# Eight modulation blocks in the recurrence, weight buffers by use, and a fourth convolution buffer

## The chip, the cores and the metric

The kernel runs on all 8 cores of one Trainium2 chip. Every core executes the same program on its own share of the requests (two context sequences of 256 tokens and one latent sequence of 1024 tokens, 1536 tokens in all) with the same weights; the cores exchange nothing. The metric is the device time in microseconds of the slowest core.

## What is computed

Two layers over 1536 tokens of width 1024. Cut to what matters, with `c` the conditioning vector of each of the two request kinds:

```
shift, scale, gate = split(silu(c) @ ada_w + ada_b)     # six blocks of 512 columns: 0,1 shift; 2,3 scale; 4,5 gate
h = x * (1 + scale) + shift
layer 0:  proj = h @ w_in
          A: bidirectional state-space scan (short conv of width 4, chunks of 128 tokens, two directions), RMS norm, gate z
          B: u = val * sigmoid(glu);  u = conv31(u);  u = silu(layer_norm(u)) * silu(gate_b)
          y = concat(A, B) @ w_out;   x = layer_norm(ALPHA * x + gate * y)
layer 1:  chunked spatial gating of v, times u, times silu(gate_c);  y = ... @ w_out;  the same closing norm
```

Outputs are both token sets and the final scan states. Each layer has six modulation blocks, `ada(L, blk)`. Layer 0's blocks 0 to 3 are needed before anything else. Its gate blocks 4 and 5 are first used after layer 0's output product, and layer 1's six blocks (shift and scale folded into `opsc[1]` and `shb1`, and its gate) at the end of layer 0 or later.

## The kernel before, in words

Five instruction streams are written out by hand, one per engine: `tensor` (PE), `scalar` (ACT), `vector` (DVE), `gpsimd` (POOL) and `sync` (SP). Each runs its list in order and waits on counted semaphores; `of(name)` is the count at which the named event has happened, and `up(name)` announces it. A wait holds up everything behind it on its engine.

**Stages.** (1) Start: x is loaded, positions are added (DVE L1019, L1020), x is transposed (PE L382) to `hT`, and the first two of eight channel tiles of branch B are projected (L394). (2) The convolution part, `for ct in range(10)`: branch tiles 2 to 7 are projected, DVE forms the gated product (L1106), SP takes it through HBM (`uD`, L1621 and L1625) into the layout of the width-31 convolution, which PE does as matmuls (`convolve`, L418) two tiles behind, against tap matrices that POOL builds (`taps`, L1415, eight instructions for each ct, two buffers). DVE adds the bias (L1135), SP stores the result to `cD`, ACT prepares sums, and PE accumulates them (`sums`, L429 and L431). In between, at the end of the loop body, come the tables of the scan on DVE (L1048 to L1095) and, for ct 2 to 8, one modulation block each (`ada(*ADA[ct - 2])` on PE and on DVE). (3) The recurrence, `for n in range(-13, 52)`, with a = n // 12 + 1 and st = n % 12: in step (a, st) PE does the projections and short convolutions of head group a (`raw` L496, `conv4` L507 and L510, `tokens` L521, `gate_z` L529), while the chunks of group a-1 are scanned (L539 to L588). Group 0's twelve steps (a = 0) have no chunks. In them the layer norm of branch B is finished: DVE scales tile ct (`branch_scale(st - 1)`, L1177), POOL adds the shifts (`branch_add`, L1422), ACT takes the silu (`branch_silu(st - 3)`, L805 and L806, one buffer `sil`), DVE multiplies with the gate (`branch_gate(st - 4)`, L1185), SP stores the result to `ltD` and reloads the buffer of that tile with a later tile from `cD` (L1676). (4) Output product of layer 0, layer 1's products (L660, L680), the gating loop (L713), the last norm.

**Modulation blocks.** A block's weights are 1024 KB as written to SBUF (converted from twice as much in HBM). On PE blocks 0 to 3 are 32 matmuls of two columns (L362); blocks 4 and 5 are 8 matmuls of 512 columns with a two-column weight (L405), and their bias row comes from SP through `adabg`. DVE reads the result (L1032, L1038). The gate goes to HBM (`gD`) once both halves are there. Block (1, 5) comes in step (0, 1), and `modulation1` (L1164 to L1169) follows it on DVE.

**Weight buffers.** There are three, `wslot`. Loads are numbered in the order of use and load i goes to buffer i % 3, after the last use of load i - 3. POOL issues them (L1408). With a modulation block between every two branch tiles, the load of branch tile ct + 1 stands behind `taps(ct - 1)` in POOL's list. Once the convolution part has begun, the x transposes done, POOL issues 18 loads of constants (`krow`, L1436 to L1439), which `sums(0)` waits for, and `wdt`; then come `taps(0)` and `taps(1)`.

**Buffers of the convolution output.** `cv2` holds two tiles while they are written; `cv3` is three buffers, of which two are `cv2` again. In SP's list tile ct + 3 is loaded after `bsilu(ct)`, and DVE's `branch_scale(ct + 3)` stands ahead of `branch_gate(ct)`. The first of these loads stands behind 32 small loads `rows_in(0)` and `rows_in(1)` of the scan's exponent rows.

The two lists that matter most here, POOL's in the convolution part and SP's in the first group:

```
            for ct in range(2, 10):
                load(3 + 2 * ct)
                if ct < 9:
                    load(4 + 2 * ct)
                if ct < 8:
                    taps(ct)
...
                    if ct + 3 < 8:
                        e.wait_ge(*of("bsilu", ct))
                        e.dma_start(out=cv3[ct % 3], in_=cD[ct + 3] ...)
```

## Time and profile before

| | us |
|---|---|
| median of 3 runs (lowest, highest) | 1338.31 (1336.5, 1339.9) |
| the profiled execution: its time | 1339.02 |
| its span, on the slowest core (core 3) | 1337.4 |
| spans of the eight cores | 1319.1 to 1337.4 |
| PE busy, share of the span | 1016.9, 76% |
| DVE, ACT, POOL busy | 679.2, 476.6, 481.2 |

The stages on core 3, by their first instructions: x is there and transposed until 96.7; first convolution matmul at 120.7; last sum at 295.6; first chunk of the scan at 430.7; layer 0's output product from 856. The page's slices show for each engine which tenths of 33.4 us it was busy in, and the clock that TensorE was granted. A timeline row is one group of equal instructions: when the first began, how long the group took, and in brackets how long the engine had been idle before it and what ended that. A row of waits adds those idle times up.

### The profile page before, as it was taken

Reading aid. Unit: us, or ns where it says so; the run is one execution under the profiler, and the core shown is the slowest. Engines: PE = TensorE matmul, PEld = TensorE weight load, DVE = VectorE, ACT = ScalarE, POOL = GpSimd, SP = SyncE. Lnnn points to the kernel's source line nnn. Section 1 sums busy time; section 2 is a strip of 40 time slices with the busy share of each in tenths; the row PEclk is TensorE's granted clock in tenths of the full one; section 3 lists DMA queues with packets and bytes.
Section 4 is the critical chain, followed back from the end, with each engine's and each line's share of the span. In section 5 each row is a group of like instructions: output and inputs, shape, how many; then the busy total and the mean of one; then the engine's idle time right before and its main releaser. Section 6 shows DMA issues by size and latency. Waiting matters only on the chain.

```text
span 1337.4 us, 18508 instructions; the slowest of 8 cores (1319.1 to 1337.4 us)
## 1 busy us (share of the span) xinstructions
PE 1016.9 (76%) x5747; PEld 493.7 (37%) x5747; DVE 679.2 (51%) x1025; ACT 476.6 (36%) x794; POOL 481.2 (36%) x412
## 2 busy tenths in 40 slices
PE   0577888967436787777777663698888899999994
PEld 0343444544112332333333221244344444444442
DVE  4343457432426544544554575265555655555675
ACT  2122333333245555456456543033334311111222
POOL 1018355353237346336423454142223000000475
PEclk9988999988578998898798755799999999999998
DMA  9958866797242210210202053942215953331242
GB/s 178 204 191 113 142 115 142 132 172 163 67 110 70 42 26 17 49 26 18 52 17 41 25 89 109 230 161 94 81 60 108 227 75 48 48 48 16 71 150 110
DMA packets 100733, 128.35 MB, mean 96 GB/s; under 512 B 42040, under 2 KB 83384, under 8 KB 96544
## 3 DMA queue, kind: packets, MB, share of 16 engines
q0 software_dynamic: 36032, 48.21, 24.5%
q1 hardware_dynamic: 64608, 78.98, 19.1%
q8 instruction: 50, 0.82, 0.3%
q14 instruction: 43, 0.35, 0.1%
HBM read 140.19 MB, written 35.18 MB: 131 GB/s over the span
## 4 chain that ended last, share of the span: by engine, by line
PE 53%; DVE 13%; DMA 10%; issue 10%; ACT 8%; POOL 4%; SPq 1%; DVEq 0%; POOLq 0%; ACTq 0%
PE ps L713 13%; PE ps L660 9%; PE ps L496 7%; PE ps L394 6%; PE ps L680 3%; PE ps L529 3%; DMA arena<-ada 3%; POOL arena L1415 2%; DMA arena<-cD 2%; DMA arena<-ltD 2%; DMA arena<-wxbc 2%; PE ps L556 2%; ACT ps L845 2%; PE ps L510 2%; PE ps L382 1%
## 5 line engine op out<-in xcount | busy, mean ns | idle before, releaser
L660 PE MATMUL ps<-arena 128*128 128x512 bf16 x768 | 176.1, 389 | 17.5 <-DMA arena<-ltD 17.5
L713 PE MATMUL ps<-arena 128*128 128x512 bf16 x768 | 175.2, 381 | 3.5 <-DVE arena L1373 3.5
L394 PE MATMUL ps<-arena 128*128 128x512 bf16 x576 | 134.6, 390 | 13.7 <-DVE arena L1106 8.6
L1569 POOL TENSOR_TENSOR arena<-arena 128x1024 f32<-128x1024 f32 x24 | 56.4, 2350 | 199.5 <-ACT arena L942 199.5
L496 PE MATMUL ps<-arena 128*128 128x512 bf16 x384 | 102.1, 425 | 33.3 <-DVE arena L1196 23.9
L1242 DVE SCALAR_TENSOR_TENSOR arena<-ps,arena 128x512 bf16<-128x512 f32 x96 | 61.9, 685 | 126.3 <-ACT ps L845 113.4
L660 PEld LDWEIGHTS ps<-arena 128*128 128x128 bf16 x768 | 76.6, 100 | 116.0 <-issue 29.0
L1415 POOL TENSOR_TENSOR arena<-arena 128x640 bf16<-128x640 f32 x64 | 84.5, 1372 | 81.3 <-PE ps L418 81.3
L713 PEld LDWEIGHTS ps<-arena 128*128 128x128 bf16 x768 | 72.9, 98 | 84.8 <-issue 5.8
L1495 POOL TENSOR_TENSOR arena<-arena 128x512 bf16<-128x512 bf16 x48 | 51.2, 1066 | 142.2 <-PE ps L588 136.1
L680 PE MATMUL ps<-arena 128*128 128x512 bf16 x384 | 89.1, 385 | 17.2 <-ACT arena L957 17.2
L1106 DVE SCALAR_TENSOR_TENSOR arena<-arena,ps 128x256 bf16<-128x256 f32 (+1 forms) x32 | 57.2, 1881 | 87.2 <-ACT arena L765 79.9
L394 PEld LDWEIGHTS ps<-arena 128*128 128x128 bf16 x576 | 56.4, 100 | 86.3 <-issue 26.3
L978 ACT ACTIVATE arena<-ps 128x512 f32<-128x512 f32 x48 | 28.8, 600 | 144.4 <-PE ps L713 144.4
L529 PE MATMUL ps<-arena 128*128 128x512 bf16 x192 | 60.2, 482 | 16.7 <-DVE arena L1196 16.7
L496 PEld LDWEIGHTS ps<-arena 128*128 128x128 bf16 x384 | 40.1, 107 | 86.8 <-issue 54.4
L1381 DVE TENSOR_TENSOR arena<-ps,arena 128x512 f32<-128x512 f32 x48 | 33.3, 693 | 71.1 <-PE ps L713 65.7
L1486 POOL TENSOR_TENSOR arena<-arena 128x256 bf16<-128x256 bf16 x88 | 57.4, 675 | 32.7 <-PE ps L539 32.6
L933 ACT ACTIVATE arena<-arena 128x1 f32<-128x1 f32 x24 | 7.1, 294 | 168.9 <-DVE arena L1323 168.9
L1313 DVE TENSOR_TENSOR arena<-ps,arena 128x512 f32<-128x512 f32 x48 | 33.2, 692 | 66.3 <-PE ps L660 39.4
L1408 POOL DMA_DIRECT2D arena<-wug x16 | 14.1, 882 | 143.3 <-PE ps L704 121.3
L845 ACT ACTIVATE ps<-ps 128x512 f32<-128x512 f32 x96 | 51.8, 579 | 32.5 <-PE ps L556 32.2
(192 smaller groups left out, 1751.7 us busy)
## 6 DMA issues: line engine op xcount, KB each, us to landing
arena<-ada POOLq DMA_DIRECT2D x12, 1024.0 KB, 13.3
arena<-xin SPq DMA_DIRECT2D x16, 512.0 KB, 9.7
arena<-wout POOLq DMA_DIRECT2D x8, 1024.0 KB, 11.9
arena<-wug POOLq DMA_DIRECT2D x16, 512.0 KB, 6.8
cD<-arena SPq DMA_DIRECT2D x8, 784.0 KB, 6.1
arena<-cD SPq DMA_DIRECT2D x8, 784.0 KB, 5.1
arena<-wbr POOLq DMA_DIRECT2D x8, 768.0 KB, 15.4
arena<-ltD SPq DMA_DIRECT2D x12, 512.0 KB, 4.9
```

The source lines that it names most:

```text
L394: m = e.matmul(b, w[:, k, j * 128:(j + 1) * 128], hT[:, k, tb * 512:(tb + 1) * 512], start=(k == 0), stop=(k == 7))
L496: m = e.matmul(b, S1[:, k, jt * 128:(jt + 1) * 128], hT[:, k, tb * 512:(tb + 1) * 512], start=(k == 0), stop=(k == 7))
L529: m = e.matmul(b, S2[:, k, j * 128:(j + 1) * 128], hT[:, k, tb * 512:(tb + 1) * 512], start=(k == 0), stop=(k == 7))
L660: m = e.matmul(b, V[:, c, kt, :] if L_ else ltt[c % 3][:, kt, :], w[:, k, :], start=(kt == 0), stop=(kt == 15))
L680: m = e.matmul(b, hT[:, k, c * 128:(c + 1) * 128], wv[vb][:, k, :], start=(k == 0), stop=(k == 7))
L713: m = e.matmul(b, w[:, k, (1 - j) * 128:(2 - j) * 128], hT[:, k, tb * 512:(tb + 1) * 512], start=(k == 0), stop=(k == 7))
L845: e.activation(b, b, AF.Exp).then_inc(*up("act_scan", "L", g, d, i))
L1106: a = e.scalar_tensor_tensor(u[:, :, o:o + w // 8].rearrange("p q j -> p j q"), bA2[i % 2][:, so:so + w].rearrange("p (j q) -> p j q", q=8 ...
L1242: e.scalar_tensor_tensor(MT[d][i % 2], ps[bank_of[("ex", g, d, i)]].rearrange("p (r i) -> p r i", r=4), 1.0, CBm[d][:, q * 128:(q + 1) * 1 ...
L1415: e.tensor_tensor(T2[ct % 2][:, g, :].rearrange("p (w c) -> p w c", c=16), wtab[:, ct * 8 + g, :].unsqueeze(2).broadcast_to([128, 40, 16]) ...
L1486: t = e.tensor_tensor(v464(xdd[k % 2][:, i, :]), v464(sets[g % 2]["x_tok"][:, c, :]), bc_p(wdd[:, c, hsl]), ALU.mult)
L1569: e.tensor_tensor(xt[c % 3], xh[c % 3], lnp["lng"], ALU.mult).then_inc(*up("pool_ln", "lnout_g", L_, c))
```

## The change

- The eight blocks that were computed in the convolution part and in step (0, 1) now come in the recurrence, at the end of steps (0, 1), (0, 4), (0, 6), (0, 8) for blocks (0, 4), (0, 5), (1, 4), (1, 5), and of steps (1, 1), (1, 4), (1, 7), (1, 10) for (1, 0) to (1, 3). On PE they take turns in banks 0 and 1 with the other fill work. `modulation1` moves to step (1, 11).
- Each load names its buffer. Branch tiles take turns in all three, `S1` (wxbc) has buffer 0, `S2` (wz) buffer 1, and the moved modulation blocks all have buffer 2. The load of the next block is issued by POOL one step after the last one's use. Branch tile ct + 3 is loaded in iteration ct, and S1(0), S2(0) and block (0, 4) in iterations 5 to 7. In the recurrence S1 of the next group is loaded at step 7 and its S2 at step 11.
- `wtab` is loaded right behind x, and `taps(0)` and `taps(1)` stand on POOL ahead of the constants, as early as their source and the memory they overwrite (x, once stored as tile `xs` 4) allow; branch tiles 3 and 4 are loaded between them and the constants.
- There are four convolution buffers, `cv4`; tile ct + 4 is loaded after `bsilu(ct)`. `gsm` and `adabg` lie elsewhere, so `branch_silu(0)` no longer waits for `gD` 1, and `adabg` holds one half row, so SP loads it four times, each after the last half was read.

```diff
-        cv3 = [A.f32(8 * NC).rearrange("p (g j) -> p g j", g=8)] + cv2
+        cv4 = [A.f32(8 * NC).rearrange("p (g j) -> p g j", g=8)]
         statB = A.f32(8 * NC).rearrange("p (q j) -> p q j", q=8)
         sil = A.f32(NTOK)
+        cv4 += [A.f32(8 * NC).rearrange("p (g j) -> p g j", g=8)] + cv2
+        gsm, adabg = A.f32(1024), A.f32(512)
...
-        ADA = [(0, 4), (0, 5)] + [(1, blk) for blk in range(6)]
-        for ct in range(10):
-            if ct < 8:
-                loads.append((("branch", ct), [(kn(wbr_d[ct], 8), 0)]))
-            if ct >= 2:
-                L_, blk = ADA[ct - 2]
-                loads.append((("ada", L_, blk), [(kn(ada_d[L_][blk], 8), 0)]))
+            loads.append((("ada", 0, blk), [(kn(ada_d[0][blk], 8), 0)], blk % 3))
+        for ct in range(8):
+            loads.append((("branch", ct), [(kn(wbr_d[ct], 8), 0)], (ct + 1) % 3))
+
+        ADA = {(0, 1): (0, 4), (0, 4): (0, 5), (0, 6): (1, 4), (0, 8): (1, 5), (1, 1): (1, 0), (1, 4): (1, 1), (1, 7): (1, 2), (1, 10): (1, 3)}
+        for L_, blk in ADA.values():
+            loads.append((("ada", L_, blk), [(kn(ada_d[L_][blk], 8), 0)], 2))
...
-            return wslot[load_of(*what) % 3]
+            return wslot[loads[load_of(*what)][2]]
...
-            def ada(L_, blk, banks=(0, 1, 2, 3)):
+            def ada(L_, blk):
                 w = weights("ada", L_, blk)
-                b = ring(banks, "ada", L_, blk)
+                b = ring((0, 1), "ada", L_, blk)
...
-                if 2 <= ct < 9:
-                    ada(*ADA[ct - 2])
...
-                        if a == 0:
-                            ada(1, 5, (0, 1))
...
+                if (a, st) in ADA:
+                    ada(*ADA[(a, st)])
...
-                if ct == 0:
-                    e.wait_ge(*of("gD", 1))
...
-                if 2 <= ct < 9:
-                    ada(*ADA[ct - 2])
...
-                if a == 0 and st == 1:
-                    ada(1, 5)
-                    modulation1()
...
+                if (a, st) in ADA:
+                    ada(*ADA[(a, st)])
+                elif (a, st) == (1, 11):
+                    modulation1()
...
-                              [(("S1", g), ("raw", g, 3, 2)) for g in range(4)] + [(("S2", g), ("z", g, 2, 1)) for g in range(4)] +
+                              [(("S1", g), ("raw", g, 3, 2)) for g in range(4)] + [(("S2", g), ("z", g, 1, 1)) for g in range(4)] +
...
+            def load(*what):
+
+                i = load_of(*what)
+                s = loads[i][2]
+                if s in in_slot:
+                    e.wait_ge(*of(*last_use[in_slot[s]]))
+                in_slot[s] = what
...
-                if ct >= 2:
-                    e.wait_ge(*of("conv", (ct - 2) * 4 + 3))
...
+            load("branch", 1)
             e.wait_ge(*of("x", 9))
-            load(6)
+            load("branch", 2)
+            e.wait_ge(*of("wtab"))
+            e.wait_ge(*of("xT", 0, 7))
+            taps(0)
+            e.wait_ge(*of("xT", 1, 7))
+            e.wait_ge(*of("xs", 4))
+            taps(1)
+            load("branch", 3)
+            load("branch", 4)
...
-            e.wait_ge(*of("wtab"))
-            taps(0)
-            taps(1)
-            for ct in range(2, 10):
-                load(3 + 2 * ct)
-                if ct < 9:
-                    load(4 + 2 * ct)
-                if ct < 8:
-                    taps(ct)
+            for ct in range(2, 8):
+                e.wait_ge(*of("conv", (ct - 2) * 4 + 3))
+                load(*("branch", ct + 3) if ct < 5 else (("S1", 0), ("S2", 0), ("ada", 0, 4))[ct - 5])
+                taps(ct)
...
+            later = dict(zip(list(ADA)[:-1], list(ADA.values())[1:]))
...
-                if st == 1:
-                    if a == 0:
-                        load(22)
-                    elif a < 3:
-                        load(22 + 2 * a)
-                    elif a == 3:
-                        load(28)
-                    elif n < 48:
-                        load(30)
-                        e.wait_ge(*of("yd", 2, 11))
-                        e.dma_start(out=wx, in_=kn(wout_d[0][1], 16)[:, 8:16, :]).then_inc(*up("d_outw0", "outw", 0, 1, 1, by=16))
+                if n == 37:
+                    e.wait_ge(*of("yd", 2, 11))
+                    e.dma_start(out=wx, in_=kn(wout_d[0][1], 16)[:, 8:16, :]).then_inc(*up("d_outw0", "outw", 0, 1, 1, by=16))
+                if 0 <= a < 4 and st == 7:
+                    load(*("S1", a + 1) if a < 3 else ("out0", 0, 0))
+                elif 0 <= a < 4 and st == 11:
+                    load(*("S2", a + 1) if a < 3 else ("out0", 0, 1))
+                if (a, st - 1) in ADA and (a, st - 1) != (1, 10):
+                    load("ada", *later[(a, st - 1)])
+                elif (a, st) == (3, 8):
+                    load("out0", 1, 0)
...
+            e.dma_start(out=wtab, in_=wtab_d.rearrange("p (g w) -> p g w", g=64)).then_inc(*up("d_wtab", "wtab", by=16))
             e.wait_ge(*of("x", 9))
-            e.dma_start(out=adabg[0:2, :], in_=rows_d[0:1, RWL["adab0g"][0]:RWL["adab0g"][0] + 1024].broadcast_to([2, 1024])).then_inc(*up("d_adabg", "adabg", 0, by=16))
...
-                    e.wait_ge(*of("cD", 0))
-                    e.dma_start(out=cv3[0], in_=cD[0].rearrange("q c j -> c q j")).then_inc(*up("d_cv0", "cvin", 0, by=16))
-                if ct == 4:
-                    e.wait_ge(*of("read", ("ada", 0, 5)))
-                    e.dma_start(out=gD[0], in_=gsm[0:2, :]).then_inc(*up("d_gD", "gD", 0, by=16))
-                    e.dma_start(out=adabg[0:2, :], in_=rows_d[0:1, RWL["adab1g"][0]:RWL["adab1g"][0] + 1024].broadcast_to([2, 1024])).then_inc(*up("d_adabg", "adabg", 1, by=16))
-            for ct in (1, 2):
-                e.wait_ge(*of("cvq", 27 + 4 * (ct - 1)))
-                e.wait_ge(*of("cD", 5 + ct))
-                e.dma_start(out=cv3[ct], in_=cD[ct].rearrange("q c j -> c q j")).then_inc(*up("d_cv%d" % ct, "cvin", ct, by=16))
-            e.wait_ge(*of("read", ("ada", 1, 5)))
-            e.dma_start(out=gD[1], in_=gsm[0:2, :]).then_inc(*up("d_gD", "gD", 1, by=16))
+                    e.wait_ge(*of("cD", 1))
+                    gate_bias(0, 4)
+                    for i in range(2):
+                        e.dma_start(out=cv4[i], in_=cD[i].rearrange("q c j -> c q j")).then_inc(*up("d_cv%d" % i, "cvin", i, by=16))
+            for ct in (2, 3):
+                e.wait_ge(*of("cvq", 19 + 4 * ct))
+                e.wait_ge(*of("cD", 4 + ct))
+                e.dma_start(out=cv4[ct], in_=cD[ct].rearrange("q c j -> c q j")).then_inc(*up("d_cv%d" % ct, "cvin", ct, by=16))
...
+                if (a, st - 1) in ADA and a == 0:
+                    L_, blk = ADA[(a, st - 1)]
+                    e.wait_ge(*of("read", ("ada", L_, blk)))
+                    if blk == 5:
+                        gates_out(L_)
+                    if (L_, blk) != (1, 5):
+                        gate_bias(*((L_, 5) if blk == 4 else (1, 4)))
                 if a == 0 and 4 <= st < 12:
                     ct = st - 4
-                    if ct + 3 < 8:
+                    if ct + 4 < 8:
                         e.wait_ge(*of("bsilu", ct))
-                        e.dma_start(out=cv3[ct % 3], in_=cD[ct + 3].rearrange("q c j -> c q j")).then_inc(*up("d_cv%d" % (ct % 3), "cvin", ct + 3, by=16))
+                        e.dma_start(out=cv4[ct % 4], in_=cD[ct + 4].rearrange("q c j -> c q j")).then_inc(*up("d_cv%d" % (ct % 4), "cvin", ct + 4, by=16))
```

## Rows read from the trace of the kernel before

**Rows 1.** waits, 284 to 430 us: who, releaser, total us, times, longest

```profile
DVE arena L1177 <- DMA arena<-cD: 53.0, 5, 14.3
...
PE ps L496 <- DVE arena L1196: 20.1, 2, 10.1
...
PE ps L529 <- DVE arena L1196: 15.0, 1, 15.0
```

**Rows 2.** chain that ended last, one turn: start us, us, what

```profile
381.03 2.20 ACT arena L806
383.29 4.99 DMA arena<-cD
388.85 1.50 DVE arena L1177 x3
390.35 1.68 DVE arena L1185
393.33 2.21 ACT arena L806
```

**Rows 3.** timeline, PE: start us, us, what, count, idle before and releaser

```profile
89.97 5.58 PE L382 MATMUL ps<-arena 128*128 128x128 f32 x32 [6.54 <-DVE arena L1020]
...
120.67 1.79 PE L418 MATMUL ps<-arena 128*128 128x196 bf16 x10 [7.94 <-DMA arena<-uD]
...
129.06 0.33 PE L429 MATMUL ps<-arena 128*128 128x392 bf16 x1
...
138.17 1.90 PE L405 MATMUL ps<-arena 128*2 128x512 bf16 x8
...
144.41 6.96 PE L394 MATMUL ps<-arena 128*128 128x512 bf16 x24 [1.83 <-DMA arena<-wbr]
...
195.90 0.94 PE L362 MATMUL ps<-arena 128*128 128x2 bf16 x32
```

**Rows 4.** timeline, PE: the recurrence's first fill work and its first chunk

```profile
305.27 6.74 PE L496 MATMUL ps<-arena 128*128 128x512 bf16 x24 [9.38 <-DMA arena<-wxbc]
...
430.72 0.60 PE L556 MATMUL ps<-arena 63*128 63x512 bf16 x2
```

**Rows 5.** timeline, DVE: positions, then tables beside taps on POOL

```profile
84.64 0.88 DVE L1019 TENSOR_TENSOR arena<-arena 128x512 f32<-128x512 f32 x1
...
169.92 0.68 DVE L1038 TENSOR_TENSOR arena<-ps,arena 2x512 f32<-2x512 f32 x1 [2.81 <-PE ps L405]
...
172.57 1.48 DVE L1057 TENSOR_TENSOR arena<-arena 128x384 f32<-128x384 f32 x1
```

**Rows 6.** timeline, POOL: taps, the add, a weight load

```profile
108.34 20.45 POOL L1415 TENSOR_TENSOR arena<-arena 128x640 bf16<-128x640 f32 x16
...
318.38 3.50 POOL L1422 TENSOR_TENSOR arena<-arena 128x1568 f32<-128x1568 f32 x1 [20.11 <-ACT arena L795]
...
321.82 0.62 POOL L1408 DMA_DIRECT2D arena<-wxbc  x1
```

**Rows 7.** timeline, SyncE's queue, end of the convolution part

```profile
279.69 0.38 SPq L1628 DMA_DIRECT2D cD<-arena  x1
...
288.01 0.81 SPq L1615 DMA_DIRECT2D arena<-rowD  x1
...
308.76 0.85 SPq L1639 DMA_DIRECT2D arena<-cD  x1
```

**Rows 8.** timeline, DVE: end of the convolution part, first group

```profile
287.40 1.04 DVE L1135 TENSOR_TENSOR arena<-ps,arena 128x392 f32<-128x392 f32 x2 [3.79 <-DMA cD<-arena]
...
316.00 1.98 DVE L1177 TENSOR_TENSOR arena<-arena,ps 128x392 f32<-128x392 f32 x4 [14.71 <-PE ps L488]
...
412.51 2.49 DVE L1185 TENSOR_TENSOR arena<-arena 128x1536 bf16<-128x1536 f32 x1
```

**Rows 9.** tile wxbc: its four loads' landing; page, part 6: ada

```profile
DMA to landing us min/median/max: 8.7/9.1/22.1
...
arena<-ada POOLq DMA_DIRECT2D x12, 1024.0 KB, 13.3
```

60 lines of the change are left out of this document (27 added, 33 removed).

## Prediction, made before the changed kernel was run

> **What bounds the kernel now.** I read the waits of the stretch from 284 to 430 us first, because PE, the busiest engine over the whole span, has its widest holes there. In these 146 us DVE waits 53 us for loads of `cD`, five times, and PE waits 35 us for DVE to copy a tokens tile, three times [rows 1]. The second view is the chain that ended last. One turn of it reads: ACT's silu 2.2 us, the load of `cD` 5.0, DVE's scaling, DVE's gate product 1.7, and the next silu starts 12.3 us after the first [rows 2]. Five turns like it stand in the chain between 333 and 405 us. The reader should see why one buffer set gives one tile per turn although there are three buffers: SP loads tile ct + 3 only after silu(ct), DVE's list has the scaling of ct + 3 ahead of the gate of ct, and silu(ct + 1) needs that gate. So load, scaling and gate of each tile stand in one line. Third, PE in order of time: in the convolution part PE is busy except for named holes, 7.9 us for `uD`, 1.8 us for a branch weight [rows 3], and at the start of the recurrence 9.4 us for wxbc; the first chunk is at 430.7 [rows 4]. The time of the whole is the time to that first chunk plus what follows it.
>
> **Start (slower).** POOL's taps now run while x is still being finished. `wtab` is issued right behind x, so I take it to be there at about 69; sixteen tap instructions take 20.45 us, 1.28 each [rows 6], so `taps(0)` lies at 69 to 79 and `taps(1)` at 79 to 90. DVE's third set of positions begins at 84.64 [rows 5], and PE waits 6.54 us for it, so it is on the path [rows 3]. Beside taps a DVE add with both inputs in SBUF takes 1.48 us although it has only 384 elements (L1057), where the 512 element add without POOL takes 0.88 or less [rows 5]. Four of the eight adds meet taps at 0.9 more each: **+4 us**, with 0 and 7 (none, all eight) as bounds.
>
> A rule of the Trainium skill would make this dearer. SBUF — State Buffer, section "Who interferes with whom", says that a VectorE instruction with two SBUF inputs and a GpSimd instruction that reads SBUF exclude each other for whole instructions, the later one blocking. By it every overlapped add could wait a full tap, and all eight would give some 10 us and a time of 1313.
>
> Behind the taps POOL now waits for branch tile 1's last matmul, to load branch 3 and 4, before it issues the 18 constants. They start about 12 us later than before, and `sums(0)` wants them at 129.06 [rows 3]. Before, they were issued ahead of 108.34 [rows 6], so they now finish issuing near 121 plus the 4 us and land at about the time they are wanted. Against up to 4 us of waiting stand up to 3 us of an earlier `uD`, since that store and reload (PE's 7.94 us [rows 3]) no longer meet the constants. I take 0, bounds -3 and +4.
>
> **Convolution part (faster).** A gate block costs PE 1.90 us, of which 0.1 overlaps the next group, and a shift or scale block 0.94 [rows 3]. Up to the last gated tile, two of the first and three of the second kind are gone: 2 x 1.8 + 3 x 0.8 = 6.0. The 1.83 us wait for a branch weight [rows 3] goes, as branch 3 is loaded an iteration earlier and nothing stands ahead of it. DVE's tables no longer wait for PE's block (2.81 us idle and 0.68 us of reading [rows 5]), so they start 3.4 us earlier where PE gains only 1.8; PE waits for these tables twice in the part, and I take 2.5 for both. Together **-10.4**, and -6.4 with the start. At the end DVE waits for the store of a `cD` tile until 287.40 [rows 8], issued at 279.69 [rows 7], 7.7 us earlier; with the blocks' loads gone I take 6. So the last sum, at 295.9 (305.27 less 9.38 [rows 4]), comes 8 us earlier. S1(0) was loaded long before and the 9.4 us disappear from PE, but what is next late is SP, not PE.
>
> **SP's queue.** The 32 small loads stand from 288.01 to 308.76 ahead of the first reload of `cD`, 20.75 us, and start 8.3 us after the store at 279.69 [rows 7]. Moved by 6.4, they end at 302.4. Behind them now stand one bias row and two reloads in a row, and with some 7 us for landing among neighbours (5.0 alone [rows 2]) DVE's first scaling can start at **310.0**, against 316.00 before, when it waited for PE [rows 8]. Bounds 307 and 313. So of the 17 us that PE gained only 6 are kept here.
>
> **The first group (faster).** With four buffers, the scaling of tile ct + 3 needs a load that silu(ct - 1) released, so a turn of about 12.3 us carries two tiles. That chain is no longer the last. The weights of the moved blocks are: all in one buffer, a load is issued only after the block before it was used, and DVE stands at its read of each. From DVE's read of one block to the next read, two steps later: scaling 2.0 [rows 8], POOL's add 3.5 and issue 0.6 [rows 6], landing 9.1 (median of wxbc, the same size; the blocks' own median amid the convolution part's traffic was 13.3 [rows 9]), PE 1.9 [rows 3], read 0.7 [rows 5]: 17.8. The nearest row is wxbc, three of whose loads were in the recurrence. The load for (0, 8) is issued behind S1(1) on the same queue, both together 18.2: 26.9. Worked through: scaling of tile 0 done at 312.0; two adds, issue, landing, PE and read give the read of (0, 5) at 331.3; (1, 4) at 349.1; (1, 5) at 376.0. Silu and gates of tiles 0 to 4 fit in between, with about 7 us to spare at (0, 6) and 13 at (0, 8). Then the gate of tile 5 at 377.4, against 412.51 [rows 8], **-35.1**, and the 18.2 us from there to the first chunk stay: 395.6 for 430.7 [rows 4]. The wait for (0, 5) is new, for PE and DVE: behind it in DVE's list stand the next scaling, tokens copy and gate, and SP waits for the read ahead of its next `cD` load.
>
> **The chunks (slower).** Four blocks of 0.94 us on PE [rows 3], one bank more to be read by DVE each, and `modulation1` with four small instructions on DVE in step (1, 11). Their loads have over 20 us each. PE is on the chain through the fill work of these groups but also has short waits for DVE and ACT in them: **+4**, bounds 0 and 8. S1 and S2 still come some 30 us ahead of use, and POOL's waits for them are for matmuls a step back: nothing, unless steps take less than 9 us. From the output product on, nothing changes.
>
> **Sum.** The profiled execution took 1339.02 (span 1337.4), 0.7 above the median 1338.31. 1339.0 - 35.1 + 4 = 1307.9, on the median's scale 1307.2. Predicted: **1307**.
>
> **Rivals.** (a) Faster still: the load behind S1(1) does not wait for it (-9), the taps meet no adds (-4), the four blocks in the chunks hide in PE's waits (-4): 1290. For it: such waits exist; against it: two transfers share the same engines. (b) The blocks' loads take their median 13.3 instead of 9.1 [rows 9], because `cD` loads and `ltD` stores run beside them: 4.2 us on two single ones, 8.4 on the pair, 16.8 in all: 1324. (c) The turn does not carry two tiles: SP's new waits for reads of blocks, ahead of its `cD` loads, keep load, scaling and gate in one line. Then only the 6 us of the earlier first scaling are kept and the chunks' 4 are paid: 1336, no change. Against it: the wait for (0, 5)'s read is one per two tiles. (d) Slower: the loads take 22.1 us, as wxbc's first did amid other traffic [rows 9]: 13 more on two, 26 on the pair, 52 in all, 1359. It decides from a landing of 16.9, where the 31 us are used up. Against it: the median of the four wxbc loads is 9.1 and the least 8.7 [rows 9].
>
> **How the numbers follow.** Differences within 0.3%, 1334.3 to 1342.3, are about what a measurement of this kernel can't tell from none. Chances: forecast (1298 to 1316) 0.52, (a) 0.14, (b) 0.21 and its neighbours up to 1334, (c) 0.07, (d) 0.06. Faster is the first three, 0.87. The range runs from 1287, just below (a), to 1326, above (b) with a little of the start's upper bound, and leaves out (c), (d) and tails, 0.18.
>
> **What would show it.** Right: first scaling near 310; PE idle for `ada` weights in steps (0, 4), (0, 6), (0, 8), the last one longest; no PE wait for wbr or wxbc; first chunk near 396; from there to the end 4 us longer than before. The step on the start is wrong if the last x transposes begin at 90 as before; the one on SP if the first scaling waits for roots. The prediction fails if the first chunk is still after 415, or if wxbc or wz now make PE wait in the later groups.

## The result, and the profile after

| | before | after |
|---|---|---|
| median of 8 runs each, us | 1340.57 (1336.50 to 1346.31) | 1352.02 (1350.13 to 1358.83) |
| ratio, 95% interval | | 1.0097 (1.0077 to 1.0117) |
| span of the profiled execution | 1337.4 (core 3) | 1348.3 (core 1) |

The change makes the kernel about 1% slower. The prediction was 1307, range 1287 to 1326, with a chance of 0.06 for slower: wrong in sign and outside its range. The ratios, here and below, are of executions in the faster of two states; in the slower one the cores of one half of the chip or of both show a lower granted clock, with any kernel. All rows of after below are of core 1. Its page, the head and part 1:

```profile
span 1348.3 us, 18513 instructions; the slowest of 8 cores (1333.8 to 1348.3 us)
PE 1026.9 (76%) x5747; PEld 498.6 (37%) x5747; DVE 704.9 (52%) x1025; ACT 477.3 (35%) x794; POOL 477.6 (35%) x412
```

The number of instructions is practically the same, yet DVE is busy 25.7 us longer. So single DVE instructions have become longer. In the prediction only the start has a term for that, some 4 us. To see where the time stands, I cut each profiled execution at four points that both kernels have. PE, timeline of after (start, us, what, in brackets the idle time before it and what ended that):

```profile
92.89 6.19 PE L382 MATMUL ps<-arena 128*128 128x128 f32 x32 [8.79 <-DVE arena L1016]
136.30 1.79 PE L418 MATMUL ps<-arena 128*128 128x196 bf16 x10 [20.06 <-DMA arena<-uD]
...
324.24 0.33 PE L431 MATMUL ps<-arena 128*128 128x392 bf16 x1
...
365.02 1.91 PE L405 MATMUL ps<-arena 128*2 128x512 bf16 x8 [1.53 <-DMA arena<-ada]
385.83 3.57 PE L405 MATMUL ps<-arena 128*2 128x512 bf16 x8 [5.91 <-DMA arena<-ada]
...
413.23 1.91 PE L405 MATMUL ps<-arena 128*2 128x512 bf16 x8 [0.43 <-DMA arena<-ada]
438.14 0.60 PE L554 MATMUL ps<-arena 63*128 63x512 bf16 x2
```

These answer to [rows 3] and [rows 4]. The table takes from them, and from the same rows of before, the first convolution group, the last sum, DVE's first scaling and the first chunk. The last column is how the prediction had it in the same pieces.

| stretch, us | before | after | difference | predicted |
|---|---|---|---|---|
| start to first convolution group | 120.7 | 136.3 | +15.6 | +4 |
| from there to the last sum | 174.9 | 187.9 | +13.0 | -12 |
| last sum to first scaling | 20.4 | 21.6 | +1.2 | +2 |
| first scaling to first chunk | 114.7 | 92.3 | -22.4 | -29 |
| first chunk to the end | 906.7 | 910.2 | +3.5 | +4 |
| span | 1337.4 | 1348.3 | +10.9 | -31 |

The table compares one core with one core, the slowest of each execution. As means over all eight cores the five differences are +11.3, +18.4, -1.3, -24.9 and +9.8 us: the loss ahead of the recurrence is the same in kind, and the last stretch costs more than the slowest core shows.

So the first group did nearly what it should, and most was lost ahead of the recurrence, in two stretches. In the first, PE waits 20.06 us for `uD` instead of 7.94 [rows 3]. SP's queue shows both halves of that (issue times):

```profile
107.20 0.38 SPq L1625 DMA_DIRECT2D uD<-arena  x1
122.99 0.33 SPq L1629 DMA_DIRECT2D arena<-uD  x1
```

The store takes 15.8 us to be landed, and the reload 13.0 more. POOL's timeline of after shows what was issued beside them, two weight loads, the first of the 18 constants and `wdt` (in the kernel before the constants and `wdt` were issued from 98.39 to 108.4, and no weight load between 62.45 and 128.70):

```profile
106.10 0.94 POOL L1407 DMA_DIRECT2D arena<-wbr  x1 [17.02 <-PE ps L394]
111.44 0.87 POOL L1407 DMA_DIRECT2D arena<-wbr  x1 [4.40 <-PE ps L394]
...
114.96 0.55 POOL L1441 DMA_DIRECT2D arena<-krow  x1
...
124.35 0.66 POOL L1445 DMA_DIRECT2D arena<-wdt  x1
```

The taps of tiles 0 and 1 ended at 89.08. It is the two loads' waits for branch tiles 0 and 1 on PE that hold them, and the constants behind them, back to these times.

Over the eight cores the first convolution group starts between 126.4 and 137.9, where before it was 119.0 to 122.2. In the second stretch DVE has four instructions of 9 us and more. DVE, timeline of after:

```profile
85.31 0.88 DVE L1015 TENSOR_TENSOR arena<-arena 128x512 f32<-128x512 f32 x1
86.11 1.79 DVE L1016 TENSOR_TENSOR arena<-arena 128x512 f32<-128x512 f32 x1
87.83 1.80 DVE L1015 TENSOR_TENSOR arena<-arena 128x512 f32<-128x512 f32 x1
89.55 0.68 DVE L1016 TENSOR_TENSOR arena<-arena 128x512 f32<-128x512 f32 x1
...
152.73 11.52 DVE L1038 CAST arena<-arena 128x128 bf16<-128x128 f32 x5
186.82 10.79 DVE L1050 CAST arena<-arena 128x384 bf16<-128x384 f32 x1
219.79 8.98 DVE L1073 CAST arena<-arena 128x192 bf16<-128x192 f32 x2
248.77 10.71 DVE L1086 TENSOR_TENSOR arena<-arena 128x192 f32<-128x192 f32 x1
```

The same instructions in the kernel before (L1042, L1054, L1077 and L1090 there; the first of each):

```profile
140.86 0.74 DVE L1042 CAST arena<-arena 128x128 bf16<-128x128 f32 x5
171.17 1.30 DVE L1054 CAST arena<-arena 128x384 bf16<-128x384 f32 x1
198.42 1.55 DVE L1077 CAST arena<-arena 128x192 bf16<-128x192 f32 x2
224.16 1.47 DVE L1090 TENSOR_TENSOR arena<-arena 128x192 f32<-128x192 f32 x1
```

POOL's timeline of after says what stands beside them:

```profile
152.76 0.90 POOL L1407 DMA_DIRECT2D arena<-wbr  x1 [27.75 <-PE ps L418]
153.67 10.22 POOL L1412 TENSOR_TENSOR arena<-arena 128x640 bf16<-128x640 f32 x8
186.20 0.94 POOL L1407 DMA_DIRECT2D arena<-wbr  x1 [22.30 <-PE ps L418]
187.16 10.22 POOL L1412 TENSOR_TENSOR arena<-arena 128x640 bf16<-128x640 f32 x8
```

The taps end at 163.89 and 197.38, the two casts at 164.25 and 197.61: each DVE instruction ends about when the last of eight taps does (L1038 is a group of five casts, of which one is held). The other two pairs are alike (taps from 218.26 and 249.03). In the kernel before, the eight taps of a tile stand between their wait and the next load's issue, and DVE's casts get in beside them. What follows on PE is in the rows of waits, 60 to 300 us:

```profile
PE ps L394 <- DVE arena L1102: 21.6, 4, 7.1
PE ps L418 <- DMA arena<-uD: 20.1, 1, 20.1
```

PE now waits 21.6 us for DVE's gated products, 8.6 before:

```profile
PE ps L394 <- DVE arena L1106: 8.6, 4, 3.7
```

Those 13 us are not the whole price, since the blocks that left the stretch should have shortened it. The windows from first convolution to last sum (busy time and count of PE, PEld, DVE, ACT and POOL, granted clock, DMA share, GB/s) show the rest, before first:

```profile
120.67:295.90 175.23, 153.96 (x1067) 85.32 (x1067) 86.04 (x110) 59.36 (x111) 86.42 (x74) 0.94 0.72 136
```

```profile
136.30:324.57 188.27, 150.49 (x916) 81.54 (x917) 105.45 (x103) 59.36 (x111) 70.31 (x58) 0.88 0.48 89
```

PE has 151 matmuls fewer and is busy only 3.5 us less, at a granted clock of 0.88 instead of 0.94. From 130 to 180 us this core had 0.81, where before had 0.97; it came to this stretch from the 20.06 us wait for `uD`, and no run separates the clock from the waits.

### The profile page after: what moved, and what is told of

The parts are those of the page before. It is cut to its first block, busy times and chain, and to the rows that moved or that the text cites. A ratio compares the mean times of both kernels' runs of the same rounds, so it can differ in the third digit from the quotient of the medians.

```text
span 1348.3 us, 18513 instructions; the slowest of 8 cores (1333.8 to 1348.3 us)
## 1 busy us (share of the span) xinstructions
PE 1026.9 (76%) x5747; PEld 498.6 (37%) x5747; DVE 704.9 (52%) x1025; ACT 477.3 (35%) x794; POOL 477.6 (35%) x412
## 3 DMA queue, kind: packets, MB, share of 16 engines
q0 software_dynamic: 36032, 48.21, 24.9%
## 4 chain that ended last, share of the span: by engine, by line
PE 57%; DVE 13%; DMA 11%; issue 9%; ACT 7%; SPq 2%; POOL 1%; DVEq 0%; POOLq 0%; ACTq 0%
PE ps L711 12%; PE ps L658 12%; PE ps L394 7%; PE ps L494 5%; DMA arena<-ada 5%; PE ps L527 4%; PE ps L678 3%; PE ps L554 2%; DMA uD<-arena 2%; PE ps L508 2%; DMA arena<-ltD 2%; ACT ps L841 1%; PE ps L382 1%; PE ps L505 1%; SPq L1619 1%
## 5 line engine op out<-in xcount | busy, mean ns | idle before, releaser
L658 PE MATMUL ps<-arena 128*128 128x512 bf16 x768 | 173.3, 385 | 19.2 <-DMA arena<-ltD 18.2
L394 PE MATMUL ps<-arena 128*128 128x512 bf16 x576 | 139.5, 400 | 27.4 <-DVE arena L1102 21.6
L658 PEld LDWEIGHTS ps<-arena 128*128 128x128 bf16 x768 | 75.8, 99 | 115.4 <-issue 26.5
L494 PE MATMUL ps<-arena 128*128 128x512 bf16 x384 | 98.7, 413 | 10.6 <-DVE arena L1190 8.6
L1102 DVE SCALAR_TENSOR_TENSOR arena<-arena,ps 128x256 bf16<-128x256 f32 (+1 forms) x32 | 57.2, 1881 | 92.6 <-ACT arena L763 82.1
L711 PEld LDWEIGHTS ps<-arena 128*128 128x128 bf16 x768 | 72.5, 97 | 83.5 <-issue 3.6
L394 PEld LDWEIGHTS ps<-arena 128*128 128x128 bf16 x576 | 57.4, 101 | 103.9 <-issue 46.5
L1412 POOL TENSOR_TENSOR arena<-arena 128x640 bf16<-128x640 f32 x64 | 82.7, 1326 | 5.8 <-DMA arena<-wtab 5.7
L527 PE MATMUL ps<-arena 128*128 128x512 bf16 x192 | 62.3, 496 | 12.3 <-DVE arena L1190 12.3
L537 PE MATMUL ps<-arena 128*128 128x256 bf16 x88 | 20.7, 325 | 55.9 <-DVE arena L1217 33.8
```

Source lines behind the costliest of these rows:

```text
L394: m = e.matmul(b, w[:, k, j * 128:(j + 1) * 128], hT[:, k, tb * 512:(tb + 1) * 512], start=(k == 0), stop=(k == 7))
L494: m = e.matmul(b, S1[:, k, jt * 128:(jt + 1) * 128], hT[:, k, tb * 512:(tb + 1) * 512], start=(k == 0), stop=(k == 7))
L527: m = e.matmul(b, S2[:, k, j * 128:(j + 1) * 128], hT[:, k, tb * 512:(tb + 1) * 512], start=(k == 0), stop=(k == 7))
L658: m = e.matmul(b, V[:, c, kt, :] if L_ else ltt[c % 3][:, kt, :], w[:, k, :], start=(kt == 0), stop=(kt == 15))
L711: m = e.matmul(b, w[:, k, (1 - j) * 128:(2 - j) * 128], hT[:, k, tb * 512:(tb + 1) * 512], start=(k == 0), stop=(k == 7))
L1102: a = e.scalar_tensor_tensor(u[:, :, o:o + w // 8].rearrange("p q j -> p j q"), bA2[i % 2][:, so:so + w].rearrange("p (j q) -> p j q", q=8 ...
```

## The experiments

Theory A: taps that start straight behind the issue of a load keep DVE out until the last one is done; that, and an unlucky start, cost what the change gains. The rivals are named with the runs. In the table each profiled execution is cut as above. Kernels between two lines ran on one chip and share the runs of the kernel before; from group to group that kernel's own median went from 1336.5 to about 1346 us, 0.7%, so a ratio is best compared within its group. The stretches are those of the slowest core of one execution.

| run | ratio (95%) | first convolution | to last sum | to scaling | to first chunk | to the end |
|---|---|---|---|---|---|---|
| before | 1 | 120.7 | 174.9 | 20.4 | 114.7 | 906.7 |
| after | 1.0097 | 136.3 | 187.9 | 21.6 | 92.3 | 910.2 |
| — | | | | | | |
| e1_load_after_taps | 0.9946 (.9927, .9966) | 128.6 | 175.1 | 22.8 | 90.8 | 914.3 |
| e2_constants_first | 1.0065 (1.0046, 1.0084) | 128.3 | 189.1 | 21.1 | 90.9 | 915.7 |
| e3_both | 0.9921 (.9894, .9947) | 128.7 | 163.8 | 22.5 | 90.6 | 914.4 |
| e4_before_dma_ahead | 1.0080 (1.0052, 1.0107) | 120.3 | 185.7 | 20.7 | 114.0 | 902.7 |
| — | | | | | | |
| e5_wait_between | 0.9749 (.9725, .9772) | 129.9 | 152.6 | 21.4 | 91.5 | 915.5 |
| e6_start_as_before | 0.9875 (.9845, .9906) | 119.4 | 175.9 | 24.4 | 91.6 | 912.4 |
| e7_blocks_in_chunks | 0.9852 (.9824, .9881) | 130.0 | 166.9 | 23.1 | 73.9 | 928.6 |
| e8_three_buffers | 1.0148 (1.0119, 1.0177) | 129.7 | 163.1 | 24.2 | 129.5 | 917.5 |
| — | | | | | | |
| e9_wait_load_behind | 0.9797 (.9778, .9816) | 126.3 | 150.9 | 25.5 | 91.7 | 912.4 |
| e10_wait_start_as_before | 0.9760 (.9745, .9774) | 119.2 | 155.3 | 22.4 | 91.3 | 915.6 |
| e11_branch_behind_uD | 0.9796 (.9783, .9808) | 124.7 | 155.5 | 18.4 | 90.5 | 918.2 |
| e12_both_again | 0.9908 (.9889, .9928) | 131.9 | 163.8 | 21.7 | 90.3 | 912.3 |
| — | | | | | | |
| e13_before_wait | 1.0090 (1.0054, 1.0126) | 120.2 | 205.4 | 19.7 | 113.9 | 895.3 |
| e14_after_wait | 0.9820 (.9786, .9853) | 136.2 | 152.7 | 20.8 | 89.9 | 914.1 |

### Where the load is issued: e1, e4

e1_load_after_taps is the changed kernel with POOL's load behind the taps, as it was before:

```diff
                 e.wait_ge(*of("conv", (ct - 2) * 4 + 3))
-                load(...)
                 taps(ct)
+                load(...)
```

> The changed kernel, with each weight load of the convolution loop issued behind that iteration's taps instead of ahead of them. Its trace shows one DVE instruction of 9 to 11.5 us in each of four iterations (L1038, L1050, L1073, L1086), ending when POOL's eight taps end; before the change the same instructions took 1.3 to 1.5 us beside taps. Theory A: eight taps that follow a DMA issue on POOL without a pause keep DVE from any instruction that reads or writes SBUF as these do until the last of them is done. Then with the load behind the taps the four take 1.5 us or less, PE's waits for DVE L1102 fall from 21.6 to about 9 us, and the time from 1352 to about 1337. Theory B: what matters is that DVE now arrives while POOL is about to start, as no modulation block stands between them any more; the load's place is nothing. Then the four long instructions stay and the time stays at 1352. Theory C: the longer iterations come from DMA traffic; then nothing changes here either.

Median 1329.3, where theory A had 1337; by the two ratios it is 1.5%, 20 us, less than the changed kernel. The long instructions are gone, and PE's waits for L1102 are 10.9 us. Not all of the gain is the edit's: the first convolution came at 128.6 on the slowest core against 136.3, though nothing ahead of it differs. In both kernels it is scattered over the cores (126.0 to 135.4 here), and a core that starts it late makes up part of that in the next stretch (162 to 163 us on the two cores that began at 135, 165 to 176 on the five that began at 126 to 129). As means over the cores that next stretch falls from 189.2 to 167.7 us.

e4_before_dma_ahead is the other way round: the kernel before, with a load of 64 KB from HBM to HBM, which nothing reads, issued right ahead of the taps of tiles 2 to 7:

```diff
                     e.wait_ge(*of("conv", (ct - 2) * 4 + 3))
+                    if ct > 2:
+                        e.wait_ge(*of("junk", ct - 1))
+                    e.dma_start(out=junkD, in_=krow_d[:, 0:128]).then_inc(*up("d_junk", "junk", ct, by=16))
                 for g in range(8):
```

> The kernel before, with one small load (64 KB from HBM to a scratch tensor in HBM, read by nothing) issued by POOL right ahead of taps 2 to 7; nothing else is changed, and every weight load stays where it was. Theory A (a DMA issue straight ahead of the taps is what lets them hold DVE): DVE's table instructions in iterations 2 to 5 each have one of some 9 to 11 us as in the changed kernel, PE's waits for DVE L1106 grow from 8.6 to about 20 us, and the time rises by 10 to 15 us to about 1352. Theory B (DVE's arrival just ahead of the taps): the modulation blocks still stand between, nothing changes but the issue, within 2 us of 1340.

Median 1348.3, 12 us more than the kernel before on its chip, about 11 of them between first convolution and last sum. Its DVE, timeline of core 0 (line numbers are one higher than in the kernel before, where the same three take 0.54, 1.55 and 0.43):

```profile
173.17 7.75 DVE L1064 TENSOR_TENSOR arena<-arena 128x384 f32<-128x384 f32 x1
204.08 7.80 DVE L1078 CAST arena<-arena 128x192 bf16<-128x192 f32 x2
233.16 9.09 DVE L1090 TENSOR_TENSOR arena<-arena 128x192 f32<-128x192 f32 x1
```

One issue ahead of the taps makes the long instructions appear in the one kernel, and moving it behind them makes them go in the other. Each of these three began 1.3 to 2.9 us after the taps did (170.27, 201.36, 231.81), so it is not that DVE came first. Theory A is shown as to the effect; what in POOL does it no row tells.

### The constants, and both: e2, e3, e12

e2_constants_first issues the 18 constants and `wdt` ahead of the loads of branch 3 and 4; e3_both is e1 and e2 together, and e12_both_again the same kernel on another chip.

```diff
             taps(1)
-            load("branch", 3)
-            load("branch", 4)
...
             e.dma_start(out=wdt, in_=kn(wdt_d, 8)).then_inc(*up("d_wdt", "wdt", by=16))
+            load("branch", 3)
+            load("branch", 4)
```

> The changed kernel, with the 18 loads of constants and wdt issued ahead of the loads of branch 3 and 4 again. In the changed kernel PE's first convolution matmul is at 136.3 (before 120.7), 3.5 us of it because the third set of x transposes comes later, the rest because the store of uD took 15.8 us (12.5 before) and its reload 13.0 (4.5 before). Theory A: the reload is slow because the constants are issued beside it. Then it takes under 6 us, the first convolution matmul comes at about 124 to 127, and the time falls by some 10 us to about 1342. Rival: the two branch weights, each 768 KB, are what slows it; they are now even closer to it, the matmul stays at 133 or later, and the time at 1350.

> Both edits of the two runs before. If both theories A hold and the gains add, about 1327, and the first chunk of the scan at about 412 instead of 438, which is what is left of the prediction. If only the taps matter, 1337; if neither, 1352.

> The kernel of e3_both once more, unchanged, so that the three others have it on their own chip. Expected by both theories: a ratio of 0.990 to 0.995 to the kernel before. Below 0.988, part of the 1.7% between e3_both and e5_wait_between was the chip.

e2 gains 4 us by the ratios, where 10 were expected: the first convolution starts at 128.3, and over the cores between 123.8 and 130.0 instead of up to 137.9. Its long DVE instructions stay (11.49, 10.77, 8.99, 10.71). e3 gains both, and its stretch from first convolution to last sum is 163.8, which is 11 less than before on the slowest cores, near the 12 that the prediction had; as means over the cores it is 163.0 against 170.8, only 8 less. From e2 to e3, which differ in the load's place alone, it falls by 25 us (189.1 to 163.8). PE's waits in e3 show that 11.0 of the 21.6 us for L1102 are still there, and its window that it also got clock back:

```profile
PE ps L418 <- DMA arena<-uD: 13.5, 2, 13.0
PE ps L394 <- DVE arena L1102: 11.0, 4, 4.3
```

```profile
128.70:292.90 164.20, 143.87 (x916) 79.14 (x917) 91.32 (x103) 59.25 (x111) 71.98 (x58) 0.95 0.46 102
```

Of the 24.1 us between after and e3 in this stretch, 10.6 are waits for L1102 and 6.6 are PE's busy time for the same matmuls, at 0.95 instead of 0.88. In e3 the same list of casts and subtractions on DVE reads:

```profile
175.53 1.29 DVE L1050 CAST arena<-arena 128x384 bf16<-128x384 f32 x1
176.93 1.48 DVE L1053 TENSOR_TENSOR arena<-arena 128x384 f32<-128x384 f32 x1
```

Each takes as long as one tap (1.28), where without taps they take 0.36 and 0.56. So taps behind a wait let one DVE instruction in between two of them, and taps behind an issue let none in.

### A wait between: e5, e9, e14, e13

e5_wait_between is e3 with the load ahead of the taps again, but with a wait for the next tile's first branch group between them:

```diff
                 e.wait_ge(*of("conv", (ct - 2) * 4 + 3))
                 load(...)
+                if ct < 7:
+                    e.wait_ge(*of("br", ct + 1, 0, 0))
                 taps(ct)
```

> The base is e3_both at 1324.5. The loop's load goes back ahead of the taps, but between the load's issue and the taps POOL waits for the next tile's first branch matmul group, some 2 to 3 us later. Theory A (DVE is held for the whole run only where the taps begin straight behind a DMA issue): the long DVE instructions (9 to 11.5 us at L1050, L1073, L1086, L1064) do not come back, the time is 1320 to 1329. Rival B (it is the DMA itself, its descriptors being written or its transfer running beside the taps, that keeps DVE out): at least three DVE instructions of 6 us or more stand beside the taps of tiles 2 to 6, and the time is 1335 to 1345.

No long instruction came back, as theory A has it, and the DMA being in flight is not what matters. But the time, 1312.5, fell below both ranges, 1.7% below e3's ratio. PE's waits, 60 to 300 us, show where; the row that has 11.0 us in e3_both reads in e5_wait_between:

```profile
PE ps L394 <- DVE arena L1102: 0.2, 1, 0.2
```

The taps start 2 to 5 us later, and by then DVE has done nearly all of its small table instructions. e5 is therefore a weak test of the first question: only one such instruction still met its taps, the cast at 174.03 beside taps from 173.85, and took 1.34 us, one tap. e9_wait_load_behind keeps that wait and puts the load behind the taps, to tell the wait from the earlier load:

> e3_both with one wait added: ahead of the taps of tiles 2 to 6, POOL waits for the next tile's first branch matmul group, as in e5_wait_between; the load stays behind the taps. e5_wait_between had come out lower than e3_both by 0.983 of it, by the ratios to the kernel before. Theory D (the gain of e5_wait_between comes from when the taps run: 2 to 5 us later DVE has its long list of small table instructions behind it): the time is that of e5_wait_between, 0.980 to 0.988 of e12_both_again, PE's wait for DVE's gated product (L1102) is under 3 us instead of 11. Rival E (it comes from the earlier issue of the load): the time is within 0.4% of e12_both_again and L1102 keeps 8 us or more of PE's waits.

e9 is 0.9888 of e12 on the same chip (0.9797 / 0.9908), L1102's waits are again 0.2 us: theory D, if a little less than its range. The other 0.6% of the 1.7% is no gain of e5's: its ratio is to a kernel before of about 1346 us on that chip, e3's to one of 1336.5. e14_after_wait puts the one line into the changed kernel and changes nothing else, and e13_before_wait puts it into the kernel before:

> The changed kernel with the same wait, between the load's issue and the taps; the load stays ahead of the taps and the constants stay behind the loads of branch 3 and 4. Theory J: DVE's instructions of 9 to 11.5 us are gone, the last sum comes at 290 to 294 instead of 324 (the 7 to 9 us of a late uD(0) remain against e5_wait_between), the first chunk at 402 to 406, and the ratio is 0.984 to 0.988, all of it from one line. Rival (the order of the constants matters as much as the taps): the ratio is above 0.990.

> The kernel before with one wait added: ahead of the taps of tiles 2 to 6 POOL waits for the next tile's first branch matmul group. Nothing of the change is in it. Theory J (when the taps run is a matter of its own, in both kernels): PE's wait for DVE's gated product (L1107 there), 8.6 us in three to four places, falls below 3 us, DVE's long list of small table instructions is over before the taps begin, the first chunk comes 4 to 8 us earlier than 430.7, and the ratio is 0.994 to 0.997. Rival K (in the kernel before the convolution part is bound by PE's larger work, and the wait changes nothing or delays the taps' own convolution): ratio 0.998 to 1.004.

e14 has 0.9820, a little better than theory J had: one wait turns a change that loses 1.0% into one that gains 1.8% (measured on two chips), although its first convolution is as late as after's. The kernel before is made 0.9% slower by the same wait. Its stretch to the last sum took 204 to 206 us on three cores and 180 to 189 on five, where before had 167 to 175. Of PE's waits on core 3, the slowest, 60 to 330 us, those that matter here are:

```profile
PE ps L418 <- DMA arena<-uD: 20.7, 2, 14.1
...
PE ps L394 <- DMA arena<-wbr: 10.1, 4, 3.4
...
PE ps L362 <- DMA arena<-ada: 6.3, 4, 2.7
PE ps L405 <- DMA arena<-ada: 3.6, 2, 2.2
...
PE ps L394 <- DVE arena L1106: 0.2, 1, 0.2
```

The wait for DVE is gone there too, but the loads that POOL issues behind the taps are now late (20.0 us of waiting for `wbr` and `ada`, 1.8 before): two a tile, in the kernel before, for three buffers in turn. PE also waits 20.7 us for `uD` on this core, 8.7 before, and its granted clock over the stretch is 0.87 against 0.94. The waits for weights are there on all cores, a second wait of 12 to 15 us for `uD` only on the three slow ones; what brings it no run isolates. Both theories missed. In these runs the later taps pay where the blocks have left the convolution part and a branch tile is loaded two tiles ahead, and not in the kernel before; so that part of the gain belongs to the change and the wait together.

### The start: e6, e10, e11

e6_start_as_before is e3 with `taps(0)` and `taps(1)` behind the constants, e10_wait_start_as_before is e5 with the same edit:

```diff
-            e.wait_ge(*of("wtab"))
-            e.wait_ge(*of("xT", 0, 7))
-            taps(0)
-            e.wait_ge(*of("xT", 1, 7))
-            e.wait_ge(*of("xs", 4))
-            taps(1)
...
             e.dma_start(out=wdt, in_=kn(wdt_d, 8)).then_inc(*up("d_wdt", "wdt", by=16))
+            e.wait_ge(*of("wtab"))
+            taps(0)
+            taps(1)
             load("branch", 3)
```

> The base is e3_both at 1324.5. The taps of tiles 0 and 1 go back behind the constants, where they stood in the kernel before; the rest is e3_both. Theory A (the taps at the start cost twice: they slow the position adds by 3.5 us, and they push the constants and the branch loads into the store and reload of uD): the third transposes start at 90 instead of 93, the first convolution group at 121 to 123 instead of 128.7, PE's wait for uD there is 8 to 10 us instead of 13, and the time is 1315 to 1319. Rival B (uD is late for another reason, the loads of branch 3 and 4 alone or the order of SP's queue): the transposes gain their 3 us, the wait for uD stays at 12 or more, and the time is 1320 to 1323. Rival C (the taps behind the constants are then themselves what the first convolution waits for): the time is 1324 or more.

> e5_wait_between with the taps of tiles 0 and 1 back behind the constants, as in e6_start_as_before. Theory A: third transposes at 90 to 91, first convolution group at 119 to 121 instead of 130, all later points 8 to 10 us earlier on every core whose granted clock in the convolution part stays above 0.9, and the time is 0.990 to 0.995 of e5_wait_between's ratio to the kernel before, so 0.965 to 0.970. Rival F (what the start gains is taken back by TensorE's clock, as on cores 2, 3, 6 and 7 of e6_start_as_before, where it was 0.79 to 0.83 from 130 to 300 us and 0.97 on cores 0 and 4): granted clock of the slowest core below 0.88 in that stretch, and a ratio of 0.972 to 0.980.

The start does what was expected in both, or nearly: transposes at 90.7 and 89.2, first convolution at 119.4 and 119.2. Part of rival C holds as well: on five of e10's cores the last thing that the first convolution waits for is the taps (7.2 us on core 3). But e6's time, 1330.1, missed theory A's 1315 to 1319, and its ratio is only 0.5% below e3's, less than the chips differ by. Its windows, from 130 us on, of core 3:

```profile
130.00:180.00 50.00, 47.13 (x306) 24.53 (x305) 30.88 (x27) 16.37 (x29) 25.25 (x20) 0.79 0.62 113
180.00:230.00 50.00, 48.82 (x238) 24.77 (x237) 31.86 (x34) 17.52 (x32) 18.87 (x15) 0.81 0.43 82
```

and of core 0:

```profile
130.00:180.00 50.00, 44.04 (x330) 24.17 (x328) 33.14 (x29) 17.44 (x31) 23.54 (x18) 0.97 0.62 123
180.00:230.00 50.00, 41.72 (x233) 21.79 (x232) 35.05 (x51) 17.61 (x32) 22.47 (x18) 0.98 0.45 99
```

On core 3 TensorE was granted 0.79 to 0.83 between 130 and 300 us, and it needs 175.9 us from first convolution to last sum; on core 0 it had 0.97 to 0.99 and needs 159.7 (278.2 less 118.5), for a span of 1299.2 against 1323.8. In e10 core 3 has a clock of 1.00 in the same two windows. Its ratio lies in rival F's range, but without F's cause. Against e5, its base, it is 0.5% shorter in median time (1305.6 and 1312.5) and not at all in ratio, on another chip; against e9 on its own chip it is 0.4% shorter (0.9760 and 0.9797), but e9 also differs in the load's place. So the 0.5 to 1.0% that I expected is neither shown nor refuted. The 7.3 us by which e10's first convolution is ahead of e9's (means of the cores, 119.8 and 127.1) are gone at the last sum (275.3 and 275.5): with the load behind the taps e9 needs 148.4 us for the stretch, e10 155.5. Why e6's cores 2, 3, 6 and 7 ran at the lower clock is open.

e11_branch_behind_uD leaves the taps early and makes the loads of branch 3 and 4 wait for the first reload of `uD`:

```diff
+            e.wait_ge(*of("uR", 0))
             load("branch", 3)
```

> e5_wait_between with one wait added at the start: the loads of branch 3 and 4, 768 KB each, are issued only when the first reload of uD has landed. Theory G (those two loads are what delays uD): PE's wait ahead of the first convolution group falls from 13 us to 4 to 7, the group starts at 121 to 124 instead of 130, the third transposes stay at 93, and the time is 0.993 to 0.997 of e5_wait_between's ratio, so 0.968 to 0.972. Rival H (uD is late by the 18 constants, which are issued in the same microseconds as its store): the wait stays at 11 or more and the time does not change.

The first convolution starts at 122.2 to 124.9 over the cores, against 126.2 to 131.8 in e5, its base, and 125.3 to 129.3 in e9: theory G on the mechanism. On the time it missed: 1309.7 us against e5's 1312.5, 0.2% instead of 0.3 to 0.7. PE waits for `uD` a second time, near the end of the stretch (8.1 us at 270.88, 15.0 in all), but so it does in e5 (6.1 of 19.0) and in e10 (8.1), so that the later loads are not the cause. No run has both loads and constants away from `uD`; the 7 to 8 us that are left are what the kernel before waits too (7.6 to 8.4 over its cores).

### The first group: e7, e8

e7_blocks_in_chunks is e3 with the gate blocks in the second group and the shift and scale blocks in the third (`modulation1` follows them, cut here):

```diff
-        ADA = {(0, 1): (0, 4), (0, 4): (0, 5), (0, 6): (1, 4), (0, 8): (1, 5), (1, 1): (1, 0), (1, 4): (1, 1), (1, 7): (1, 2), (1, 10): (1, 3)}
+        ADA = {(1, 1): (0, 4), (1, 4): (0, 5), (1, 7): (1, 4), (1, 10): (1, 5), (2, 1): (1, 0), (2, 4): (1, 1), (2, 7): (1, 2), (2, 10): (1, 3)}
```

> The base is e3_both at 1324.5. The four gate blocks leave the first group's steps (0, 1) to (0, 8) and go to the second group's (1, 1) to (1, 10), and the four others from there to the third group's. Nothing of the computation changes. Theory A (in the first group the chain of the blocks' loads is what holds the tiles up, as the prediction has it): PE's 7.8 us and DVE's 16.2 us of waiting for these blocks go, first scaling to first chunk falls from 90.6 us to 78 to 84, four more gate blocks in the chunks cost 3 to 8, and the time is 1316 to 1324. Rival B (the chain of cD loads, silu and the gates, which take 4.4 us instead of 1.7 beside POOL, is just as late): first scaling to first chunk stays above 86, and the time is 1324 to 1331.

e8_three_buffers is e3 with `ct % 3` for `ct % 4`, and `cD` tile ct + 3 for ct + 4:

> The base is e3_both at 1324.5. The ring of cD tiles has three buffers instead of four, filled in the order of the kernel before. Theory A (the fourth buffer is what makes a turn carry two tiles): one turn of about 12.3 us carries one tile again, first scaling to first chunk is 105 to 115 us instead of 90.6, and the time is 1339 to 1349. Rival B (the moved blocks and their loads set the pace of the first group, and the fourth buffer gives nothing): the stretch stays within 4 us of 90.6, and the time is 1321 to 1329.

With the blocks away the first group takes 73.9 us from first scaling to first chunk instead of 90.6: blocks and loads are worth 17 us there (14 as means over the cores), somewhat more than theory A had. But the chunks take 928.6 instead of 914.4, and that gives back 14 (12 as means), above the upper bound of 8; which wait takes them stays open. The span is 1322.5 against e3's 1320.0, and the ratios, from two chips, differ by 0.7%: what moving them further is worth lies between nothing and that.

With three buffers the same stretch is 129.5 us. DVE's waits, 284 to 450 us, in e8_three_buffers:

```profile
DVE arena L1171 <- DMA arena<-cD: 81.9, 8, 22.1
DVE arena L1034 <- PE ps L405: 9.7, 2, 6.8
```

The fourth buffer is worth 39 us in this arrangement, where I expected 14 to 24: without it each tile's load stands in one line with scaling, gate and silu again, and now amid the blocks' loads and waits too, so a turn is 12 to 26 us (the last three scalings at 374.86, 386.98 and 412.75). Against the kernel before with its turns of 12.3 us [rows 2], moving the blocks without a fourth buffer costs 15 us in this stretch.

## Why the prediction was wrong, by its own steps

**Convolution part, -10.4.** This step failed. Its sum was near without the missing term: with the load behind the taps (e3) the stretch is 11 us shorter than before on the slowest cores and 8 as means, where 12 were predicted. Not each term was: the 2.5 us less of waiting for DVE did not come, since that wait was 11.0 in e3 and 8.6 before. What it left out is the order of POOL's own list, where the diff moves the load from behind the taps to ahead of them. The prediction costed the load's landing, and not what the issue does to the taps behind it and through them to DVE. Price: 24.1 us (187.9 against e3's 163.8), of which 10.6 are PE's waits for L1102 and 6.6 longer matmuls at the lower granted clock, for which the prediction has no term either. The sentence "branch 3 is loaded an iteration earlier and nothing stands ahead of it" looks only at the DMA.

**Start, +4 for taps beside the position adds.** Right in size, with fewer adds than it had: the third transposes begin 2.9 us later, the tiles behind them 3.5 (100.21 after 96.68). Two adds and not four took 1.8 instead of 0.68, and the set began at 85.31 instead of 84.64 [rows 5]: 0.7 and two times 1.1. By the Trainium skill (SBUF — State Buffer, section "Who interferes with whom") a VectorE instruction with two SBUF inputs waits for a whole GpSimd instruction: 1.79 - 0.68 = 1.11, less than one tap of 1.28, agrees for these adds. The long casts, which end with the eighth tap, are more than a lock that is held for one instruction gives by itself, and there the measurement decides.

**Constants and `uD`, taken as 0, bounds -3 and +4.** This step failed, and its bounds too: +12.7 on the slowest core (15.6 less the 2.9), +8.9 as means. The prediction took it that store and reload of `uD` would no longer meet the constants; the store met the two loads of 768 KB instead, and the reload the constants, as the issue times from 106.10 to 124.35 show. As means over the cores the first convolution comes at 132.3 in after; with the constants ahead of the loads (e2) at 127.8; with the loads behind the reload too it is 123.6 in e11, against 128.3 in e5 and 127.1 in e9; and with the taps as well behind the constants, and the loads behind them, at 119.8 (e10), where the transposes are 3 us earlier. So constants and loads each cost some 4 us.

**SP's queue.** Right: first scaling 22.4 us after the beginning of the last sum predicted (310.0 less 287.6), 21.6 measured.

**First group, -35.1 with the 6 that SP kept.** Right in mechanism, 7 us short in size. The chain of the blocks' loads is there: DVE reads them at 347.76, 367.10, 389.65 and 415.38, intervals 19.3, 22.6 and 25.7 us where 19.3, 17.8 and 26.9 were predicted. The term that was too small is the landing, taken as 9.1: the three that set these intervals took 9.8, 11.4 and 15.2, where the prediction had 9.1 twice and 18.2 for the one behind S1(1). The block at 385.83 also took PE 3.57 us instead of 1.9 (granted clock 0.50 from 385 to 390). From the last read to the first chunk it is 22.8 instead of 19.6, since the gates beside POOL's adds take up to 5.4 us instead of 1.7.

**Chunks, +4.** +3.5 between the two slowest cores, and that is luck: as means over the cores it is +9.8, outside the bounds of 0 and 8, and the other versions with the same eight steps for the blocks have 912.3 to 918.2 us, 6 to 12 more than before's 906.7. This term was too small; which wait takes the rest stays open.

**Rivals.** Rival (d) ends near the time that was measured, for another reason: no block's load made PE wait more than 5.9 us. The first chunk, which the prediction wanted at 415 at the latest, is at 438, and what lies ahead of the recurrence took more than these 23 us.

**What stands in the end.** The best version that I ran, e10, has 0.9760 (0.9745 to 0.9774), 1305.6 us. That it is near 1307 is no merit of the prediction: its start is 1.5 us shorter than before where 4 more were predicted, its convolution part 20 where 12 were, its first group 23 where 29 were, and its chunks are 9 longer where 4 were. It has a wait in it that the changed kernel lacks.

## What to carry to other kernels

When a change moves a DMA issue within the queue of an engine that also computes, look at what runs straight behind it and at who works on SBUF beside it, not only at when the data land. Put a run of GpSimd work behind a real wait and, where its due time allows, at a moment when VectorE has only PSUM products to do: here one such wait turned 1.0% slower into 1.8% faster. And price such a wait in the kernel at hand, since in the kernel before it cost 0.9%: a queue's later work has to have the slack for it. Compare all cores, not only the slowest of one execution: here they showed that a late first convolution was made up for in part, and that the chunks cost more than they seemed to.
